# Attention value products written transposed, with the output norms moved into the output projection

## What was changed

The value product swaps its operands: the values are the weights and the transposed probabilities, 256 queries wide, move, so that the output has head columns on partitions. The division by the softmax sum moves ahead of the transposes, onto GpSimd. The mix turns only split into high and low parts what is already turned. The sums of squares of the outputs go over heads on VectorE and over partitions through eight one-column products on TensorE. The roots are no longer applied to the outputs but at the projection's evacuation, for which each of the projection's column chunks is halved into a neighbourhood part and a latent part.

```diff
# chunks of the output projection
-            chunk("out", w_out_v[:, :, 512 * c:512 * c + 512], 512, None, KD, at=512 * c)
+            for part in range(2):
+                chunk("out", w_out_v[:, 8 * part:8 * part + 8, 512 * c:512 * c + 512], 512, None, 8, at=512 * c,
+                      n=c, part=part)
# GpSimd
+            def scale_probs(first, cols):
+                for u in range(first, first + NU):
+                    pool.wait_ge(rden_ready, u + 1)
+                    for i in range(2):
+                        v = cols(p_sb[u % 2][:, i, :], i)
+                        pool.tensor_scalar(v, v, rden[:, u, i:i + 1], None, ALU.mult).then_inc(probs_scaled, 1)
# ScalarE, attend
+                    if first and s <= 8:
+                        take_turn(mix_turns[(s - 1) // 4], ((s - 1) % 4,))
# ScalarE, in the pieces
                 if p == OUT0:
-                    square_outputs(o_mla, "mla", ssum[2])
+                    root(ROOTS["na"], NT)
+                    take_turn(mix_turns[2])
+                    take_turn(mix_turns[3])
+                    square_heads(o_mlaT, "mla")
+                if p == OUT0 + 2:
+                    root(ROOTS["mla"], NT)
# VectorE, evacuation of the projection
-                        dve.tensor_tensor(h, ps[:, t, :], h, ALU.add).then_inc(evac_dve, 1)
+                        dve.scalar_tensor_tensor(h, ps[:, t, :], rs_out[ch["part"]][:, t:t + 1], h, ALU.mult, ALU.add)\
+                           .then_inc(evac_dve, 1)
# VectorE, attend
+                for s in range(0 if first else 2, 3):
+                    maxima(s)
+                for s in range(NU + 1):
+                    if s == 0:
+                        invert(first)
+                    if s + 1 < NU:
+                        invert(first + s + 1)
+                    if s + 3 < NU:
+                        maxima(s + 3)
...
+                        dve.tensor_copy(dst, src).then_inc(out_ready, 1)
# TensorE
+            def sum_tokens(i):
...
+                for t in range(NT):
+                    mm = pe.matmul(ps[:, 7, t:t + 1], o_squares[:, P * t:P * t + P], ones1[:, :], start=True, stop=True)
+                mm.then_inc(tokens_summed, 1)
...
                 def turn_probs(u):
-                    pe.wait_ge(exp_done, 2 * u + 2)
+                    pe.wait_ge(probs_scaled, 2 * u + 2)
...
-                    for i in range(2):
-                        for k in range(2):
-                            mm = pe.matmul(ps[:, 4 + u % 2, P * i:P * i + P], pT_sb[u % 2][:, k, i, :],
-                                           v[:, 2 * g + k, P * h:P * h + P], start=k == 0, stop=k == 1)
+                    for k in range(2):
+                        mm = pe.matmul(ps[:, 4 + u % 2, 0:SEQ], v[:, 2 * g + k, P * h:P * h + P],
+                                       pT_sb[u % 2][:, k, :, :].rearrange("p q n -> p (q n)"),
+                                       start=k == 0, stop=k == 1)
                     mm.then_inc(pv_done, 1)
...
-                if first:
-                    scores(first)
-                    scores(first + 1)
-                    scores(first + 2)
-                    do_turn(mix_turns[0])
-                    turn_probs(first)
...
-                else:
-                    turn_probs(0)
-                    turn_probs(1)
-                    scores(2)
-                    scores(3)
...
+                for s in range(0 if first else 2, 3):
+                    scores(first + s)
+                for s in range(NU + 1):
+                    if s + 3 < NU:
+                        scores(first + s + 3)
...
                     if s < NU:
                         turn_probs(first + s)
-                    values(first + s - 1)
+                    if s >= 1:
+                        values(first + s - 1)
```

More of the change, by code:

```diff
@@ L190, in hybrid_layer @@
     rs_x = small("rs_x", [P, NT])
-    ssum = [small("ssum_x", [P, NT, 4]), small("ssum_na", [P, NT]), small("ssum_mla", [P, NT]),
-            small("ssum_h", [P, NT, 4]), small("ssum_proj", [P, 32])]
+    ones1 = small("ones1", [P, 1])
+    rs_out = [small(f"rs_out{i}", [P, NT]) for i in range(2)]
+    ssum = [small("ssum_x", [P, NT, 4]), small("ssum_h", [P, NT, 4]), small("ssum_proj", [P, 32])]
     assert TOP[0] <= 229344, TOP[0]
@@ L245, in hybrid_layer @@
         out_ready = sem("out_ready")
+        rden_ready = sem("rden_ready")
+        probs_scaled = sem("probs_scaled")
+        heads_summed = sem("heads_summed")
+        tokens_summed = sem("tokens_summed")
+        ones_set = sem("ones_set")
         router_done = sem("router_done")
@@ L351, in hybrid_layer, with turn, turn_src @@
         turns = []
-        def turn(nb, split, src, dst, gain=None, rows=P, again=None):
+        def turn(nb, split, src, dst, gain=None, rows=P, again=None, turned_already=False):
             turns.append(dict(nb=nb, split=split, src=src, dst=dst, gain=gain, rows=rows, banks=[4, 5, 6, 7],
-                              again=again))
+                              again=again, here=turned_already))
             return len(turns) - 1
+        def turn_src(tn, b):
+            return tn["src"][b] if tn["here"] else ps[0:tn["rows"], tn["banks"][b], :]
         def cols_of(buf, b, w=P):
@@ L397, in hybrid_layer @@
             last_turn[id(ch["stg"])] = ch["turns"][-1]
-        mix_turns = [turn(4, True, [cols_of((o_na, o_mla)[i // 2], 4 * (i % 2) + b) for b in range(4)],
+        mix_turns = [turn(4, True, [(o_naT, o_mlaT)[i // 2][:, 4 * (i % 2) + b, :] for b in range(4)],
                           [mix_block(4 * i + b) for b in range(4)],
-                          [cc("g_mix", 4 * i + b, 1) for b in range(4)]) for i in range(4)]
+                          [cc("g_mix", 4 * i + b, 1) for b in range(4)], turned_already=True) for i in range(4)]
         router_turns = [turn(2, False, [cols_of(hid_x, 2 * i + b) for b in range(2)],
@@ L409, in hybrid_layer @@
         within = {i: [i] for i in range(1, 4)}
-        within.update({OUT0 + i: [mix_turns[i + 1]] for i in range(3)})
         for c, ch in enumerate(chunks):
@@ L438, in dves_of @@
             return tn["nb"] if tn["split"] else tn["nb"] // 2
-        TURNED = [sum(q["nb"] for q in turns[:i]) for i in range(len(turns) + 1)]
+        TURNED = [sum(0 if q["here"] else q["nb"] for q in turns[:i]) for i in range(len(turns) + 1)]
         BY_ACT = [sum(acts_of(q) for q in turns[:i]) for i in range(len(turns) + 1)]
@@ L509, in hybrid_layer @@
         norm_index["h"] = len(norm_index)
-        ROOTS = {k: i + 1 for k, i in norm_index.items()}
+        ROOTS = {k: i + 1 for i, k in enumerate([k for k in norm_index if k not in ("na", "mla", "h")] +
+                                                ["na", "mla", "h"])}
         SQ, NORMED = [], []
@@ L516, in hybrid_layer @@
             rows = isinstance(key, str)
-            SQ.append((SQ[-1] if SQ else 0) + (4 * NT if key in ("x", "h") else NT if rows else 1))
-            NORMED.append((NORMED[-1] if NORMED else 0) + (0 if key == "h" else NT if rows and key != "x" else 1))
+            SQ.append((SQ[-1] if SQ else 0) + (4 * NT if key in ("x", "h") else NREQ if rows else 1))
+            NORMED.append((NORMED[-1] if NORMED else 0) + (0 if key == "h" else 1))
         turn_norm = {i: norm_index[ch["post"]] for ch in chunks if ch["kind"] == "norm" for i in ch["turns"]}
-        turn_norm.update({i: norm_index["na" if n < 2 else "mla"] for n, i in enumerate(mix_turns)})
         RAW_COUNT = []
@@ L709, in _ @@
                 if p == out_first + 6:
-                    sp.wait_ge(turned, TURNED[mix_turns[1] + 1])
+                    sp.wait_ge(turn_dve, BY_DVE[mix_turns[1] + 1])
                     load_piece(0, 1)
                 if p == out_first + 9:
-                    sp.wait_ge(turned, TURNED[mix_turns[3] + 1])
+                    sp.wait_ge(turn_dve, BY_DVE[mix_turns[3] + 1])
+                    sp.wait_ge(sq_done, SQ[norm_index["mla"]])
                     load_piece(0, RING)
@@ L874, in take_turn @@
                     if tn["split"] or b % 2 == 0:
-                        act.wait_ge(turned, TURNED[i] + b + 1)
+                        if not tn["here"]:
+                            act.wait_ge(turned, TURNED[i] + b + 1)
                         dst = tn["dst"][b][0] if tn["split"] else tn["dst"][b]
@@ L878, in take_turn @@
                         if tn["again"] is not None:
-                            act.activation(tn["again"], ps[0:tn["rows"], tn["banks"][b], :], ACT.Copy, scale=g)
-                        act.activation(dst, ps[0:tn["rows"], tn["banks"][b], :], ACT.Copy, scale=g)\
+                            act.activation(tn["again"], turn_src(tn, b), ACT.Copy, scale=g)
+                        act.activation(dst, turn_src(tn, b), ACT.Copy, scale=g)\
                            .then_inc(turn_act, 1)
@@ L897, in attend @@
             def attend(first, scale, from_psum):
[L898 to L918, removed]
+                if first:
```

(114 more changed lines are left out.)

92 lines of the change are left out of this document (44 added, 48 removed).

## The program it belongs to

```
xn = rmsnorm(x, norm1_g);  proj = xn @ w_in
out_na  = neighbourhood_attention(q_na, k_na, v_na, na_rpb)      # 8 heads x 128
out_mla = dense_bidirectional_attention(q_mla, k_mla, v_mla)     # 8 heads x 128
mixed = concat([rmsnorm(out_na, na_out_norm), rmsnorm(out_mla, mla_out_norm)])
h = x + mixed @ w_out
y = h + expert_choice_ffn(rmsnorm(h, norm2_g), w_router, w_gate, w_up, w_down)
```

## Baseline

| what | us |
|---|---|
| median of 3 runs (lowest to highest) | 1678.9 (1677.81 to 1679.44) |
| span of the profiled execution | 1679.5 |
| TensorE matmuls busy | 1592.1 (95%) |
| VectorE busy | 540.5 (32%) |
| ScalarE busy | 351.0 (21%) |
| GpSimd busy | 24.8 (1%) |

### Its profile

The page is one execution under the profiler, slowest core; times in us unless marked ns, Lnnn a source line. Parts: engine busy times, 40 slices in busy tenths (PEclk is TensorE's granted clock), DMA queues, the critical chain, the costliest instruction groups (busy, mean ns, idle before and its releaser), DMA issues.

```text
span 1679.5 us, 18765 instructions
## 1 busy us (share of the span) xinstructions
PE 1592.1 (95%) x7916; PEld 924.3 (55%) x7916; DVE 540.5 (32%) x803; ACT 351.0 (21%) x563; POOL 24.8 (1%) x25
## 2 busy tenths in 40 slices
PE   9999999999999999999999898898998998998997
PEld 8888888888789888873333323333332333233233
DVE  4544323634885432331122022121221230221213
ACT  5422223623456522220000000000000000000000
POOL 1200000000000000000100000000000000000000
PEclk9999999999999999999999999999999999999999
DMA  9532332224310642188999999999999999999998
GB/s 300 134 101 78 106 100 59 60 95 101 101 51 1 218 158 101 51 344 334 431 412 434 429 433 432 430 435 430 433 431 431 435 428 435 429 433 432 428 428 309
DMA packets 83096, 479.03 MB, mean 285 GB/s; under 512 B 19520, under 2 KB 33472, under 8 KB 69344
## 3 DMA queue, kind: packets, MB, share of 16 engines
q1 hardware_dynamic: 81680, 475.11, 69.8%
q0 software_dynamic: 1072, 2.77, 0.8%
q10 hardware_dynamic: 288, 0.34, 0.1%
HBM read 473.07 MB, written 6.03 MB: 285 GB/s over the span
## 4 chain that ended last, share of the span: by engine, by line
PE 75%; DMA 22%; DVE 2%; issue 0%; ACT 0%; SPq 0%; DVEq 0%; ACTq 0%; POOL 0%; POOLq 0%
PE ps L1824 19%; PE ps L1491 12%; PE ps L1493 12%; PE ps L1492 12%; DMA ring_pair<-w_up 11%; DMA ring_pair<-w_gate 9%; PE ps L1807 7%; PE ps L1789 3%; PE ps L1761 2%; PE ps L1608 2%; DMA ring_pair<-w_down 1%; PE ps L1666 1%; PE ps L1644 1%; PE ps L1890 1%; PE ps L1654 1%; DVE y L1353 1%
## 5 line engine op out<-in xcount | busy, mean ns | idle before, releaser
L1824 PE MATMUL ps<-ring_pair,xeT 128*64 128x512 f32 x1968 | 453.0, 609 | 59.4 <-DMA ring_pair<-w_gate 29.8
L1824 PEld LDWEIGHTS ps<-ring_pair,xeT 128*64 128x64 f32 x1968 | 144.2, 139 | 360.2 <-issue 291.8
L1807 PE MATMUL ps<-ring_pair,hidT 128*64 128x512 f32 x944 | 205.8, 593 | 0.0
L1493 PE MATMUL ps<-w_hi,actT_lo 128*128 128x512 f32 x509 | 198.2, 389 | 0.0
L1492 PE MATMUL ps<-w_lo,actT_hi 128*128 128x512 f32 x509 | 198.1, 389 | 0.0
L1491 PE MATMUL ps<-w_hi,actT_hi 128*128 128x512 f32 x505 | 197.9, 392 | 0.1
L1072 DVE TENSOR_TENSOR w_lo<-w_raw,w_hi 128x2048 fp32r<-128x2048 f32 (+1 forms) x55 | 125.0, 2272 | 192.4 <-ACT w_hi L825 192.4
L825 ACT ACTIVATE w_hi<-w_raw 128x2048 fp32r<-128x2048 f32 (+1 forms) x56 | 105.5, 1883 | 182.9 <-PE ps L1493 177.1
L1353 DVE TENSOR_TENSOR y<-y,ps 128x1024 f32<-128x1024 f32 x64 | 77.8, 1221 | 199.9 <-PE ps L1789 199.9
L1807 PEld LDWEIGHTS ps<-ring_pair,hidT 128*64 128x64 f32 x944 | 74.6, 137 | 121.9 <-issue 118.2
L1016 ACT ACTIVATE hid<-ps 128x512 f32<-128x512 f32 x15 | 9.0, 597 | 511.5 <-PE ps L1824 511.5
(11 more groups left out here) (253 smaller groups left out, 1525.8 us busy)
## 6 DMA issues: line engine op xcount, KB each, us to landing
ring_pair<-w_gate SPq DMA_DIRECT2D x28, 4096.0 KB, 19.0
ring_pair<-w_up SPq DMA_DIRECT2D x26, 4096.0 KB, 20.7
ring_pair<-w_down SPq DMA_DIRECT2D x26, 4096.0 KB, 20.7
w_raw<-w_in SPq DMA_DIRECT2D x31, 1024.0 KB, 5.4
w_raw<-w_out SPq DMA_DIRECT2D x16, 1024.0 KB, 5.1
ring_pair<-w_up SPq DMA_DIRECT2D x8, 2048.0 KB, 17.6
ring_pair<-w_down SPq DMA_DIRECT2D x8, 2048.0 KB, 21.7
ring_pair<-w_gate SPq DMA_DIRECT2D x7, 2048.0 KB, 12.1
```

Of the source, the lines that this page charges most:

```text
L1493: mm = pe.matmul(out, a_lo, hi[:, k, :], start=False, stop=kk == ch["nk"] - 1)
L1807: mm = pe.matmul(ps[64 * n:64 * n + 64, 2 + h, :], hidT[:, 2 * (a % 2) + k, 64 * (a // 2):64 * (a // 2) + 64], w[:, k, 1024 * h + 512 * n: ...
L1824: mm = pe.matmul(ps[64 * half:64 * half + 64, m // 4, :], xeT[:, b, c, 64 * n:64 * n + 64], w[:, c, 512 * half:512 * half + 512], start=m ...
```

## Measured

Run time stayed within half a per cent, up by 0.15%.

The changed kernel takes 1681.6 us (median of 20 runs, 1679.11 to 1683.07) against 1678.87 us (20 runs, 1677.34 to 1680.56): a ratio of 1.0015 with a 95% interval of 1.0009 to 1.0021. It is a little slower, by 2.7 us, where 5 us less were forecast.

What follows compares the result with a forecast made beforehand. The prediction took TensorE to set the pace in both attention stages and the output projection; -5.7 us there and +1 us at the projection gave about -5 us, so 1674.0 us, range 1669.5 to 1679.0.

Steps and rivals of the forecast that it cites:

- The saving on TensorE: Both attention stages and output projection: 64 transposes go (7.6 us), eight one-column products add at most 1.9 us; net -5.7 us.
- The stall at the projection: First output pieces: splits, squares and reductions delay the next weight split 1 to 2 us; +1 us or a little more.
- The neighbourhood start: Start of the neighbourhood stage: loses about what closing most of its 1.8 us of gaps wins.
- GpSimd: priced from the wrong row: Attention loop: scaling 160 or 256 columns takes 0.2 to 0.4 us, two per unit, hidden by the loop.
- The prediction's strongest way to the other side: About 1 us per GpSimd scaling, 0.5 us waits in 16 neighbourhood units, 3 us projection stall: 1684 us; slower overall 0.10.
- Time saved ahead of the experts reaches the end: Expert stage: streams weights and starts when the router has its result, so time saved earlier should reach the end whole.

## Afterwards

### Why the prediction was wrong

The prediction said 1674 us, 5 us faster. The kernel came out at 1681.6 us, 2.7 us slower than 1678.9.

**The main cause.** TensorE lost its saving in waits that the change itself made. The largest: in the first projection pieces (a piece is four blocks of weights and their products) ScalarE and VectorE got a chain of work that must end before the third piece can start, and TensorE stood idle for 3.85 us there, then ran on a lower clock that cost another 1.4 us. With only the squares and head sums of the latent outputs moved two pieces later, the kernel took 1676.8 us, 4.8 us less than the changed kernel. With the first reciprocals of both attention stages issued earlier as well, 1672.05 us.

On the way from the first neighbourhood score to the first expert product the forecast was -4.7 us (5.7 saved, 1 lost), and the traces have +2.2. Of the 6.9 us between them 4.5 lie in the projection, 1.5 in the latent stage and 0.9 in the neighbourhood stage.

**The saving on TensorE: right.** The forecast took 7.6 us off TensorE for 64 transposes, charged 1.9 us for the token sums, and gave the transposed value products nothing. With those squares and sums moved two pieces later, the time from the first projection product to the evacuation of the first column chunk fell from 45.62 us before to 41.83: 3.8 us, which is what three mix turns of 1.91 us less two token sums of 0.95 us come to. Four 256-wide passes took 1.03 us, eight 128-wide ones 1.06 us in the latent stage.

**The stall at the projection: mis-sized, the step that failed most.** The prediction saw that the next weight split would be late by "1 to 2 us" and wrote +1 us or a little more. It measured 5.3 us (3.85 of wait, 1.4 of clock). It gave no duration for the squares and the sums in that chain, so which of them it had too short is not known. The head sums, which read words 1024 bytes apart, took 3.83 us each; this kernel's other sums over 2048 values, which read neighbouring words, take 2.28 us, 3.1 us less for the two. And the second half's squares wait for the first half's sum, because they share a buffer, so the two halves run one after the other; two buffers were not tried. Written so that the sum reads neighbouring words, it took 2.29 us, but the squares then took 4.12 us instead of 1.90 and the kernel 1684.0 us.

The Trainium skill (Vector Engine (DVE) Microarchitecture Reference, "Measured stream behaviour on trn2") gives VectorE, for an operation on two sources, about 1.05 ns per column for neighbouring words and 1.73 where one source hops 4 KiB at every element. These traces agree in kind, for a sum and with a hop of 1 KiB: 2.29 us for 2048 is 1.12 ns, 3.83 us is 1.87 ns.

**The clock: left out.** The prediction priced a wait at its length. Behind a 3.85 us wait the granted clock was 0.57 over the next 4 us, where the kernel before has 1.00. With filler products in that wait, and nothing else changed, the clock stayed at 1.00 and the stretch behind it, from the third piece to the evacuation, fell from 22.48 to 21.05 us. The median went from 1681.6 to 1680.2 us, but the intervals of the two ratios to the kernel before overlap (1.0009 to 1.0021 and 0.9995 to 1.0013), so it is the stretch that shows the price. The Trainium skill (TensorE: Matmul & The Clock Gate, "Part 1: The HAM clock gate") says that an idle TensorE drops to half rate and that only activity releases it; the trace agrees.

**The neighbourhood start: seen, and too small.** The prediction expected the gaps in the loop to close and the slower start to cost about the same, 1.8 us each. Once running, a unit takes 1.90 us instead of 2.18, which wins 4.2 us over 15 intervals. But TensorE waited 1.02 us for the values to leave PSUM, then 2.09 us for GpSimd, and behind that the clock was 0.57 again, so from the first neighbourhood score to the first latent score it took 226.90 us instead of 226.04. Moving the first two reciprocals forward took the second wait and the slow clock away, and the same way took 224.86 us.

**The latent start: missed.** The first mix turn that stood there was to give 1.9 us. It had covered the time in which the first probabilities become ready. Without it TensorE waited 1.64 us for the first unit's scalings, which take 1.8 us, and the stage gained 0.4 us (47.47 to 47.06). With the stage's first reciprocal moved ahead of the third unit's maximum on VectorE the wait was 0.31 us and the stage 45.73 us.

**GpSimd: priced from the wrong row.** From a copy of 2048 columns in 1.9 us the prediction took 0.2 to 0.4 us for a scaling. It took 0.68 us for 160 columns and 0.92 us for 256. In the steady state the loop mostly hid this, as forecast: with one of each unit's two scalings on VectorE, and the other repairs in place, TensorE's waits for GpSimd fell from 3.2 to 0.8 us and the time came to 1671.3 us, not clear of the 1672.05 without that edit. The prediction's strongest way to the other side, 1684 us, had a scaling of 1 us, a neighbourhood unit that waits 0.5 us in each of 16, and a stall of 3 us at the projection. The stall came, and larger; the waits in each unit did not, so that the measured time lies near the 1684 us of this rival is partly luck.

**Time saved ahead of the experts reaches the end: right.** Against the kernel before, timed beside each, the way to the first expert product and the time moved together: +2.2 and +2.7 us in the changed kernel, -1.2 and -1.4 with the reciprocals earlier, -2.8 and -2.7 with the sums deferred, -5.7 and -7.4 with both, -8.6 and -8.2 with the scaling split as well. The differences of up to 1.7 us are not accounted for; from the first expert product to the end these traces have 914.5 to 916.9 us, and the one of the kernel before 918.2.

### What to carry to other kernels

When work moves off the engine that sets the pace, write down the chain of the work that the others now have ahead of its next input, with the duration of each link in its own access pattern, not that of the nearest op of the same size. A wait that looks small may have been covered by the very work that is removed: the first unit of a stage, before the pipeline is filled, is where to look. And when a saving is missing, look for the few long waits before touching the loop: here moving three reciprocals, and the squares and sums of one output, in their engines' order turned 0.15% slower into 0.4% faster.

### What the runs showed of the hardware

ScalarE pays for scattered writes: 2048 squares took 1.90 us into neighbouring words and 4.12 us into words 32 bytes apart, 2.2 us more, where VectorE's sum paid 1.5 us for reading words 1024 bytes apart (2.29 to 3.83 us).

GpSimd's scaling by a value per partition, in place, costs more per column than its copy. From 160 to 256 columns it grew from 0.68 to 0.92 us, 2.5 ns a column, where the copy of 2048 columns took 1.89 us, 0.92 ns a column. That slope is rough, as the 160 columns are pieces of wider rows and the 256 are not. With one of each unit's two scalings on VectorE, those left on GpSimd rose to 0.79 and 1.08 us. Why was not tried.
